# Three quarters instead of half of a projection's weights split ahead, by way of memory

### What does this kernel compute?

```python
def conformer_conv(h, pw1, pw1_b, dw, dw_b, ln_g, ln_b, pw2, pw2_b):
    z = h @ pw1.astype(h.dtype) + pw1_b.astype(h.dtype)
    z = z[..., :D_MODEL] * jax.nn.sigmoid(z[..., D_MODEL:])
    z = causal_dwconv(z, dw) + dw_b.astype(h.dtype)
    z = jax.nn.silu(layernorm(z, ln_g, ln_b))
    return z @ pw2.astype(h.dtype) + pw2_b.astype(h.dtype)

def sq_relu_mlp(h, w1, w2):
    a = jax.nn.relu(h @ w1.astype(h.dtype))
    return (a * a) @ w2.astype(h.dtype)
```

### Which lines change?

Three quarters of the projection's weights (48 parts) are split ahead. The MLP's groups take one and two parts in turn: a group of even number splits one part after the sixth of its eight weight halves, a group of odd number one after the third and one after the eighth. A group of the projection then has three split slices (24 products of a 128 x 128 tile) and one raw half (8 plain products) where it had two and two. Its tiles 8 to 11 of the normed input get high and low parts too, and the sums of the convolution move to other memory, so VectorE waits for the last stores before it first writes them.

```diff
-PRE = 2 * KT
+PRE = 3 * KT
+RAW_SKIP = 3 * UNSPLIT // 2
...
-        rest = nc.alloc_sbuf_tensor_at("rest", [P, 6 + BLOCK_TAPS, T], F32, offset=used + 16384)
-        ln_squares, ln_sum, ln_sum_sq, folds = rest[:, 0:4, :], rest[:, 4, :], rest[:, 5, :], rest[:, 6:6 + BLOCK_TAPS, :]
+        rest = nc.alloc_sbuf_tensor_at("rest", [P, 4 + BLOCK_TAPS, T], F32, offset=work_at + 4 * KT * T)
+        sums2 = nc.alloc_sbuf_tensor_at("sums2", [P, 2, T], F32, offset=work_at + 4 * 11392)
...
-            with sp.Fori(0, KT // 2 - 1) as i:
-                for g in range(2):
-                    for h in range(2):
-                        sp.wait_ge(pw_used, 6 * i + 3 * g + h + 1)
-                        pw_load(4 * i + 2 * g + h + SPLIT, 2 * g + h)
-                    pw_chunk(2 * i + g, g)
...
+            def pw_four(i, loads):
+
+                for g in range(4):
+                    for h in range(3):
+                        n = 3 * g + h
+                        if n < loads:
+                            sp.wait_ge(pw_used, 16 * i + 4 * g + h + 1)
+                            pw_load(12 * i + n + SPLIT, n % SPLIT)
+                    pw_chunk(4 * i + g, 2 * i + g // 2, g // 2, g % 2)
+
+            with sp.Fori(0, KT // 4 - 1) as i:
+                pw_four(i, 12)
+            pw_four(KT // 4 - 1, 12 - SPLIT)
...
+            def pre_high_parts(q, j, place):
+
+                if j % 2 == (place != 1):
+                    pre_high_part(q, 3 * j // 2 + (place == 2))
+
             def pre_high_part(q, j):
 
-                p, n = j % 2, 8 * q + j
+                p, n = j % 2, 12 * q + j
...
+                    if layer == 0:
+                        pre_high_parts(q, 4 + j, 0)
                     if last:
                         split(G, 3, 4, 5, skipped=skipped)
                     else:
                         split(G, 2, 3, 4, 5, skipped=skipped)
                     if layer == 0:
-                        pre_high_part(q, 4 + j)
+                        pre_high_parts(q, 4 + j, 1)
                     split(G, 6, 7, skipped=skipped)
+                    if layer == 0:
+                        pre_high_parts(q, 4 + j, 2)
...
+                if g == 1:
+                    for p in range(2):
+                        dve.wait_ge(pre_hi_out[p], 16 * (PRE // 2 + 1))
+                        dve.wait_ge(pre_lo_out[p], 16 * (PRE // 2 + 1))
                 if g:
                     add_blocks(g - 1, 1)
...
-                for i in range(2):
-                    r = (2 * g + i) % SPLIT
-                    pe.wait_ge(pw_hi_in[r], 16 * (g // 2 + 1))
-                    pe.wait_ge(pw_lo_in[r], 16 * (g // 2 + 1))
+                for i in range(3):
+                    r, times = (3 * g + i) % SPLIT, (3 * g + i) // SPLIT
+                    pe.wait_ge(pw_hi_in[r], 16 * (times + 1))
+                    pe.wait_ge(pw_lo_in[r], 16 * (times + 1))
...
-                for k in range(8):
-                    kt = 8 + k
+                r, h = g // 2 % RAW, g % 2
+                pe.wait_ge(raw_in[2 * r + h], 16 * (2 * G_PW1 + g // 4 + 1))
+                for k in range(4):
+                    kt = 12 + k
```

More of the change, by code:

```diff
@@ L126, in param @@
             return pt[:, a:b]
-        rest = nc.alloc_sbuf_tensor_at("rest", [P, 6 + BLOCK_TAPS, T], F32, offset=used + 16384)
-        ln_squares, ln_sum, ln_sum_sq, folds = rest[:, 0:4, :], rest[:, 4, :], rest[:, 5, :], rest[:, 6:6 + BLOCK_TAPS, :]
+        rest = nc.alloc_sbuf_tensor_at("rest", [P, 4 + BLOCK_TAPS, T], F32, offset=work_at + 4 * KT * T)
+        sums2 = nc.alloc_sbuf_tensor_at("sums2", [P, 2, T], F32, offset=work_at + 4 * 11392)
+        folds, ln_squares = rest[:, 0:BLOCK_TAPS, :], rest[:, BLOCK_TAPS:4 + BLOCK_TAPS, :]
+        ln_sum, ln_sum_sq = sums2[:, 0, :], sums2[:, 1, :]
         acts = work[:].rearrange("p (n t) -> p n t", t=T)
@@ L279, in pw_load, with pw_chunk @@
                 sp.dma_start(wlo[:, r].rearrange("p a b -> p (a b)").bitcast(F32), pw_lo[half]).then_inc(pw_lo_in[r], 16)
-            def pw_chunk(g, r):
-                sp.wait_ge(pw_used, 3 * g + 3)
-                for h in range(2):
-                    load_half(4 * G_PW1 + RAW + g, r, h)
+            def pw_chunk(g, c, r, h):
+                sp.wait_ge(pw_used, 4 * g + 4)
+                load_half(4 * G_PW1 + RAW + c, r, h)
             for r in range(SPLIT):
@@ L296, in _ @@
                 sp.wait_ge(pre_lo_out[p], 16 * (PRE // 2 + 1))
-            with sp.Fori(0, KT // 2 - 1) as i:
-                for g in range(2):
-                    for h in range(2):
-                        sp.wait_ge(pw_used, 6 * i + 3 * g + h + 1)
-                        pw_load(4 * i + 2 * g + h + SPLIT, 2 * g + h)
-                    pw_chunk(2 * i + g, g)
-            for g in range(2):
-                pw_chunk(KT - 2 + g, g)
-            with sp.Fori(2 * G_PW1 + KT // 2 + 1, 2 * (G_END - UNSPLIT // 2)) as i:
+            def pw_four(i, loads):
[9 more added lines that the diff above has]
+            pw_four(KT // 4 - 1, 12 - SPLIT)
+            with sp.Fori(2 * G_PW1 + KT // 4 + 1, 2 * G_END - RAW_SKIP) as i:
                 for r in range(RAW):
-                    split_chunk(i, r, 4 * UNSPLIT)
+                    split_chunk(i, r, 2 * UNSPLIT)
             for n, (a, b) in enumerate(OUT_TILES):
@@ L353, in high_part @@
                 r = i // 2 % RAW
-                act.wait_ge(raw_in[i % SPLIT], 16 * (2 * G - skipped + i // 4 + 1))
+                act.wait_ge(raw_in[i % SPLIT], 16 * (2 * G - RAW_SKIP * skipped // UNSPLIT + i // 4 + 1))
                 act.wait_ge(half_free, 8 * (G - skipped) + i + 1)
@@ L593, in pre_high_part @@
                     pre_load(n + 1, 1 - p)
-                act.wait_ge(pre_in[p], 16 * (4 * q + j // 2 + 1))
-                act.wait_ge(pre_hi_out[p], 16 * (4 * q + j // 2 + 1))
+                act.wait_ge(pre_in[p], 16 * (6 * q + j // 2 + 1))
+                act.wait_ge(pre_hi_out[p], 16 * (6 * q + j // 2 + 1))
                 copy(pre_hi[p][:], pre_raw[p][:]).then_inc(pre_high, 1)
@@ L606, in mlp @@
                     copy(hid[:, 4 * j:4 * j + 4, 0, :], padded[:, :, 0:T]).then_inc(hid_hi, 1)
+                    if layer == 0:
+                        pre_high_parts(q, j, 0)
                     split(G, 3, 4, 5, skipped=skipped)
                     if layer == 0:
-                        pre_high_part(q, j)
+                        pre_high_parts(q, j, 1)
                     split(G, 6, 7, skipped=skipped)
+                    if layer == 0:
+                        pre_high_parts(q, j, 2)
                 for j in range(3 if last_norm else 4):
@@ L616, in mlp @@
                         e = 8 + 8 * layer + j
-                        norm_part(e, None if layer or j > 1 else j, x[:, 4 * j:4 * j + 4, :],
+                        norm_part(e, None if layer or j > 2 else j, x[:, 4 * j:4 * j + 4, :],
                                   lambda: split(G, 2, skipped=skipped))
@@ L697, in _ @@
             nc.scalar.activation(flat_small[:, 0:1], eps, ACT.Sqrt)
-            act.wait_ge(pw_used, 3 * KT)
+            act.wait_ge(pw_used, 4 * KT)
             for i in range(2):
@@ L815, in norm_part @@
                 if gain is not None and not unsplit:
-                    hi_parts = e + 1 - (2 if e >= 12 else 0)
+                    hi_parts = e + 1 - (1 if e >= 12 else 0)
                     dve.wait_ge(xg_hi, hi_parts)
@@ L821, in norm_part, with pre_low_parts @@
                 if G is not None:
+                    if pre is not None:
+                        pre_low_parts(*pre, 0)
                     split(G, 4, 5, skipped=skipped)
                     if pre is not None:
-                        pre_low_part(*pre)
+                        pre_low_parts(*pre, 1)
                     split(G, 6, 7, skipped=skipped)
+                    if pre is not None:
+                        pre_low_parts(*pre, 2)
+            def pre_low_parts(q, j, place):
+                if j % 2 == (place != 1):
+                    pre_low_part(q, 3 * j // 2 + (place == 2))
             def pre_low_part(q, j):
-                p, n = j % 2, 8 * q + j
+                p, n = j % 2, 12 * q + j
                 dve.wait_ge(pre_high, n + 1)
-                dve.wait_ge(pre_lo_out[p], 16 * (4 * q + j // 2 + 1))
+                dve.wait_ge(pre_lo_out[p], 16 * (6 * q + j // 2 + 1))
                 tt(pre_lo[p][:], pre_raw[p][:], pre_hi[p][:].bitcast(F32), ALU.subtract).then_inc(pre_low, 1)
@@ L1058, in onto_residual @@
                     split(G, 1, skipped=skipped)
-                    norm_part(e, j, gain, j == 0, G, gain == "o_norm" and j > 1, skipped, pre)
+                    norm_part(e, j, gain, j == 0, G, gain == "o_norm" and j > 2, skipped, pre)
                 else:
@@ L1062, in onto_residual @@
                     dve.wait_ge(x_part, part + 1)
-                    split(G, 1, 2, 3, 4, 5, skipped=skipped)
+                    split(G, 1, skipped=skipped)
```

(43 more changed lines are left out.)

### Where does the old version spend its time?

The page is one execution under the profiler, slowest core; times in us unless marked ns, Lnnn a source line. Parts: engine busy times, 40 slices in busy tenths (PEclk is TensorE's granted clock), DMA queues, the critical chain, the costliest instruction groups (busy, mean ns, idle before and its releaser), DMA issues.

```text
span 2172.9 us, 37716 instructions
## 1 busy us (share of the span) xinstructions
PE 2124.9 (98%) x14196; PEld 1984.2 (91%) x14196; DVE 1543.1 (71%) x1539; ACT 1168.4 (54%) x1474; POOL 38.2 (2%) x56
## 2 busy tenths in 40 slices
PE   8999999999999999999999999899999999999997
PEld 8999998999999999999998999799999999999997
DVE  7767647667766766766786899978665765765766
ACT  5644445444554555545554888765444444544454
POOL 0000000000000000000000012000000000000000
PEclk9999999999999999999999999999999999999999
DMA  6534334466787877878778876255665666566564
GB/s 243 182 114 136 117 98 140 147 217 213 261 287 259 285 274 273 284 263 284 268 277 297 313 254 231 83 192 198 207 201 195 207 196 205 196 199 204 197 205 139
DMA packets 128022, 464.18 MB, mean 214 GB/s; under 512 B 14512, under 2 KB 14896, under 8 KB 127920
## 3 DMA queue, kind: packets, MB, share of 16 engines
q1 hardware_dynamic: 112032, 406.12, 55.5%
q10 hardware_dynamic: 15120, 54.53, 6.4%
q0 software_dynamic: 768, 2.10, 0.6%
HBM read 427.04 MB, written 35.65 MB: 213 GB/s over the span
## 4 chain that ended last, share of the span: by engine, by line
PE 86%; DVE 10%; ACT 2%; issue 1%; DMA 1%; DVEq 0%; SPq 0%; ACTq 0%
PE ps L1297 43%; PE ps L1299 21%; PE ps L1272 4%; PE ps L1274 4%; PE ps L1276 4%; PE ps L1432 3%; DVE rest L1112 2%; PE ps L1368 2%; DVE wlo L762 2%; DVE work L1135 1%; DVE rest L1120 1%; DMA wlo<-pw_lo 1%; ACT whi L356 1%; PE ps L1427 1%; PE ps L1596 1%
## 5 line engine op out<-in xcount | busy, mean ns | idle before, releaser
L762 DVE TENSOR_TENSOR wlo<-raw,whi 128x1024 fp32r<-128x1024 f32 x672 | 818.7, 1223 | 402.6 <-ACT whi L356 386.1
L356 ACT ACTIVATE whi<-raw 128x1024 fp32r<-128x1024 f32 x672 | 709.0, 1057 | 574.4 <-PE ps L1299 494.3
L1297 PE MATMUL ps<-hid,whi 128*128 128x512 f32 x2240 | 734.5, 382 | 0.6 <-DVE hid L1202 0.6
L1297 PE MATMUL ps<-xg,whi 128*128 128x512 f32 x2048 | 671.8, 382 | 0.4 <-ACT sq_part L402 0.4
L1299 PE MATMUL ps<-hid,wlo 128*128 128x256 f32 x2240 | 610.6, 273 | 0.0
L1299 PE MATMUL ps<-xg,wlo 128*128 128x256 f32 x2048 | 558.2, 273 | 0.0
L1297 PEld LDWEIGHTS ps<-hid,whi 128*128 128x128 f32 x2240 | 423.4, 189 | 60.1 <-issue 1.1
L1297 PEld LDWEIGHTS ps<-xg,whi 128*128 128x128 f32 x2048 | 387.1, 189 | 54.5 <-ACT sq_part L402 0.7
L1299 PEld LDWEIGHTS ps<-hid,wlo 128*128 128x128 f32 x2240 | 430.1, 192 | 0.0
L1299 PEld LDWEIGHTS ps<-xg,wlo 128*128 128x128 f32 x2048 | 393.2, 192 | 0.1
L1272 PE MATMUL ps<-xg,whi 128*128 128x256 f32 x768 | 220.1, 287 | 0.9 <-DVE wlo L762 0.9
(11 more groups left out here) (239 smaller groups left out, 2042.2 us busy)
## 6 DMA issues: line engine op xcount, KB each, us to landing
raw<-in_wts SPq DMA_DIRECT2D x704, 512.0 KB, 4.6
pre_raw<-in_pw ACTq DMA_DIRECT2D x32, 512.0 KB, 9.9
pw_hi<-pre_hi ACTq DMA_DIRECT2D x32, 512.0 KB, 6.7
pw_lo<-pre_lo ACTq DMA_DIRECT2D x32, 512.0 KB, 8.3
whi<-pw_hi SPq DMA_DIRECT2D x32, 512.0 KB, 5.2
wlo<-pw_lo SPq DMA_DIRECT2D x32, 512.0 KB, 6.1
x<-in_xt ACTq DMA_DIRECT2D x7, 512.0 KB, 6.7
work<-in_rows POOLq DMA_DIRECT2D x12, 128.0 KB, 3.7
```

Source lines behind the costliest of these rows:

```text
L356: nc.scalar.activation(whi[:, i % SPLIT].rearrange("p a b -> p (a b)"), raw[:, r, HALF * (i % 2):HALF * (i % 2) + HALF], ACT.Copy).then_in ...
L762: tt(wlo[:, i % SPLIT].rearrange("p a b -> p (a b)"), raw[:, i // 2 % RAW, HALF * (i % 2):HALF * (i % 2) + HALF], whi[:, i % SPLIT].rearra ...
L1297: mm(ps[:, 4 * par + n, :], whi[:, r, k, cols], woven_parts(operand[:, kt]), start=(kt == 0), stop=False)
```

### How fast was the old version?

| | before |
|---|---|
| time, median of 3 runs | 2173.71 us (2173.27 to 2174.49) |
| the profiled execution: time, span | 2174.71 us, 2172.9 us |
| busy over the span: TensorE, VectorE, ScalarE | 98%, 71%, 54% |
| the first MLP, 501 to 1174 us: TensorE, VectorE, ScalarE busy | 671.8, 480.8, 349.7 of 673 us |
| the projection's first part, 1174 to 1262 us | 87.5, 70.0, 66.0 of 88 us |
| the projection's later part, 1262 to 1374 us | 110.5, 106.0, 96.7 of 112 us |
| DMA in these three stretches | 272, 301, 217 GB/s |

### Faster or slower?

Slower: a run takes 0.6% more time than it did.

The kernel became slower by 0.6%: 2187.01 us (median of 5, 2183.69 to 2188.18) against 2173.27 us (2172.68 to 2174.49), a ratio of 1.006 with a 95% interval of 1.005 to 1.0071, or 13.7 us. The profiled execution took 2188.18 us, its span is 2186.4 us.

What follows compares the result with a forecast made beforehand. It took TensorE to bound the first projection groups and VectorE, at 12.4 us a group, the later ones. Group 1 13.5 us late, about 3.5 won back, leaves some 10; plus 1 for the MLP: 2184.5 us, 8 in 10 between 2177 and 2191.

Steps and rivals of the forecast that it cites:

- The chain that it named as the cause: Start of projection: part 47's load 9.9 us, copy and subtraction 2.3, store 8.3, then slice 4's load 6.1, landing about 1204.5.
- A group needs 11.5 us instead of 12.26 on TensorE: Projection groups: 24 split and 8 plain products save 0.77 us each; five or six groups win back about 3.5 us.
- Slice 4: Second slice of projection group 1: wanted at 1188, predicted to land at about 1204.5 because SyncE waits for part 47's store.
- TensorE stalls some 16 us there: Projection group 1: TensorE waits for slice 4, so the group ends at 1213.4 instead of 1199.9, 13.5 us late.
- The MLP loses 1 us to its extra copies and traffic: MLP: 16 more copies and subtractions and 24 MB of extra traffic add 1 us.
- The other side: Start of projection: last part's load and store land in time for group 1, gaining 4 us: 2170; chance of faster 0.08.

### Why was the prediction right?

It forecast 2184.5 us with a range of 2177 to 2191; 2187.0 us was measured, slower by 13.7 us. The chain that it named as the cause was the right one; how near its figure came is in part luck, since several of its terms were off in opposite ways.

The main cause of the measured outcome is the turn from the MLP to the projection, which grew by 12.35 us, from 27.15 to 39.5 us between the MLP's end and the sums of the projection's group 1. The last prepared part is fetched only behind the last MLP group, while the DMA engines are full, and the first groups of the projection, which now want their loaded slices sooner, stand still for it and for what queues beside it. Only 3.4 us of that are won back later. That it is when these transfers are asked for, and not how many bytes the kernel moves, is shown by two edits that keep every byte. With all parts prepared two places earlier the kernel took 2176.9 us, 10.1 less, and the turn 32.3. With two raw halves, not wanted before group 2, also asked for behind the slices, it took 2170.1 us, 16.9 less, and the turn 28.3; that time cannot be told from the kernel before (ratio 0.9981 to 1.0001).

- *A group needs 11.5 us instead of 12.26 on TensorE, and this helps only the first six groups, some 3.5 us in all.* Right: 11.49 us a group, and 3.4 us won back between the sums of group 1 and of group 15; where VectorE sets the pace, its 12.39 us a group did not change.
- *Slice 4, the fifth split part to be loaded back and the second that group 1 needs, lands at about 1204.5, behind the load of the last part, number 47 (9.9 us), its split and its store (8.3 us).* Right as a chain, and shown by a run: with SyncE's wait for the last stores alone moved behind, the kernel took 2178.5 us, 8.5 less. The terms differed. The load went out 4.3 us later than reckoned, since the MLP ended 4.6 us later, and took 12.4 us, while the DMA engines were full at 404 GB/s. The store took only 3.6 and slice 4 then 4.6 us, with a share of the DMA engines of 0.73 and 0.83. By luck the errors cancelled: the terms of the prediction add up to 1204.2, and slice 4 landed at 1206.0.
- *TensorE stalls some 16 us there, and group 1 ends 13.5 us late.* The turn grew by 12.35 us, but the stall was spread. TensorE waited 2.5 us ahead of slice 0, 5.5 ahead of slice 2 and only 3.3 for slice 4, 11.3 us in all where the kernel before waits 1.7, and it ran 5 us and 3.6 us at about half clock behind the last two waits, which cost some 4.2 us more (an estimate, from granted clocks of 0.50 and 0.53). With 2 x 0.77 us off for two shorter groups that makes about 12.2 us. The prediction had no wait inside group 0 and no fall of the clock. These losses were hidden behind slice 4 as long as that came last; with the wait moved and parts 45 and 46 both put into the last group but one, the kernel took 2182.3 us with a wait of 5.5 us for slice 2. The Trainium skill's page "DMA: Bandwidth & Descriptors" ("Issuing engines are not separate DMA queues") says that transfers begun by ScalarE and by SyncE run on the same 16 DMA engines and interleave; the trace agrees, with part 47's load on one queue and slice 2's low half on the other taking 12.4 and 15.5 us at a DMA share of 1.02.
- *The MLP loses 1 us to its extra copies and traffic.* This is the mis-sized term: 3.8 us in the profile, and 0.6 to 3.4 in five other kernels that move as many bytes, least where all parts are prepared two places earlier (1.5 and 0.6). With a third of the parts' traffic from the second quarter on left out it lost 1.7 us, and TensorE's waits there fell from 3.1 to 1.0 us. ScalarE waited 93.9 us for raw weight halves where it had waited 5.5, most of it covered. How much of the loss is traffic, how much the sixteen more copies and subtractions, and how much where they stand, stays open; the traffic was not taken away whole.
- *The other side, that the last part lands in time and the kernel gains 4 us (2170).* It did not happen in the kernel as changed, but with the order mended the time was 2170.1 us.

### What carries over to other kernels?

When work is moved ahead by way of memory, follow the last item of it to its first use: its load, its store and the load back are a serial chain, and a blanket wait for "all stored" puts that whole chain in front of the first item loaded back. At a turn between stages count the bytes that are asked for ahead of the one that is wanted next, on all queues together, and ask for what is wanted later behind it. When a limit is removed and the time does not move, look for the next wait just behind it before dropping the theory.

### What did the runs show of the hardware?

The landing time of a transfer of 512 KB on one and the same queue, SyncE's, depended on what else was under way: the median of the raw weight loads is 4.8 us, while low halves of slices asked for at the turn took up to 18.1 us, with the DMA engines full at 404 GB/s over all queues. The Trainium skill's "DMA: Bandwidth & Descriptors" ("Where 436 GB/s comes from") puts the ceiling of the fabric at 435 GB/s; the highest of the stretches shown here, 423 GB/s, is in line with that. The same section of the Trainium skill has the memory's side bind at about 358 GB/s for transfers between memory and the chip's buffers; here such transfers ran at up to 423 GB/s, so that figure did not bind this one core.

A wait of TensorE could cost more than its length. Behind the waits of 4.5 to 5.5 us for slice 2, in the kernel as changed and in variants of it, the granted clock was at 0.50 to 0.56 for some 5 us. With the parts two places earlier and the raw halves last there was no such wait, and it was at 1.00 in that place, but at 0.63 for 3 us behind the one wait of 2.49 us. A wait of the same length did not always do it: behind the 2.53 us for slice 0 in the kernel as changed the clock stayed at 1.00. The two stretches, in this order:

```profile
1177.00:1180.00 3.00, 3.00 (x19) 3.00 (x19) 2.96 (x3) 1.06 (x1) 0.00 (x0) 0.63 1.03 423
...
1180.00:1183.00 3.00, 3.00 (x28) 3.00 (x29) 2.97 (x3) 1.64 (x2) 0.00 (x0) 1.00 1.03 416
```

"TensorE: Matmul & The Clock Gate" of the Trainium skill ("Part 1: The HAM clock gate") says that idleness puts the engine at 4 of 8 pulses, 1.2 GHz, and activity releases it; the 0.50 of the stretch from 1191 to 1196 us agrees.
